# First three iterations of the far-tile loop written out for every engine, with the start-up loads in another order

## The diff under test

All four engines that compute, except GpSimd, and the load queue get a hand-written order for what comes ahead of iteration 3 of the loop over far tiles; the loops start at 3 (the load queue's at 2) where they started at 0. No operation is added or dropped, and no buffer is moved.

- Loads: pieces 3 to 7 of `w_ada` now stand ahead of `wlr` and of token tile 1 (`load_xt(1)`); the key weights come earlier; each `load_bias` stands ahead of the loads of rows (`load_xr`) and of statistics that it followed.
- TensorE: the turning of the shift row is in two halves; the scale columns are interleaved with the shift rows; the keys of tile 0 are computed in pieces (1, 1, 3 and 3 of the 8 blocks of the inner dimension) between `gate_logits(0)`, `low_rank(1)` and the rest of `key_shift`; `low_rank(1)` stands ahead of most of the keys of tile 0; the far products of tile pair 0 start after the keys of tile 2.
- ScalarE and VectorE: splits of key weights, statistics and the steps of the decays in an order that answers to TensorE's; `norm_xt(1)` and `split_h(1)` come behind the scale; the low part of `wlr_own` is computed later, and TensorE's `low_rank(0)` waits for one `wlr_ready` where it waited for two.

The diff, with moved and unchanged definitions left out:

```diff
...
             load_stats(1)
             load_ada(2)
             load_xt(0)
-            load_ada(3)
-            load_ada(4)
+            for n in range(3, 2 * 4):
+                load_ada(n)
             sp.dma_start(wlr_in[:, :, :], wlr_d).then_inc(wlr_loaded, 16)
-            load_ada(5)
+            load_wk(0)
             load_xt(1)
-            load_ada(6)
-            load_ada(7)
             load_gk(0)
-            load_bias(0)
-            load_stats(2)
-            load_wk(0)
             load_wk(1)
             load_wk(2)
             load_wk(3)
+            load_stats(2)
+            load_bias(0)
+            load_xt(2)
+            load_xr(0)
+            load_gk(1)
             load_stats(3)
-            load_xr(0)
+            load_xt(3)
             load_stats(4)
-            for it in range(ROUNDS):
+            load_xr(1)
+            load_bias(1)
+            load_stats(5)
+            load_stats(6)
+            for it in range(2, ROUNDS):
                 if it == FAR:
                     sp.wait_ge(k_done, FAR)
...
                     load_chunk(2)
                 if it % 2 == 0 and it // 2 + 1 < SLOTS + 1:
                     load_gk(it // 2 + 1)
-                if 1 <= it < FAR:
+                if it % 2 and it // 2 + 1 < SLOTS:
+                    load_bias(it // 2 + 1)
+                if it < FAR:
                     load_xr(it)
                 if it + 5 < TILES:
                     load_stats(it + 5)
-                if it % 2 and it // 2 + 1 < SLOTS:
-                    load_bias(it // 2 + 1)
             load_gk(SLOTS + 1)
             for n in range(3, len(CHUNKS)):
                 if CHUNKS[n] == ("pin", 0):
...
                                      start=(k == 0), stop=(k == KT - 1))
                 last.then_inc(ada_rowed, 1)
-            def turn_shift():
-                for k in range(KT):
-                    pe.wait_ge(row_copied, k // 4 + 1)
+            def turn_shift(half):
+                pe.wait_ge(row_copied, half + 1)
+                for k in range(4 * half, 4 * half + 4):
                     last = pe.matmul(ps[:, S_BANK, k:k + 1], shift_row[0:1, P * k:P * k + P], one_col[0:1, :], start=True, stop=True)
                 last.then_inc(shift_turned, 1)
...
             def low_rank(t):
                 pe.wait_ge(h_ready, t + 1)
                 if t == 0:
-                    pe.wait_ge(wlr_ready, 2)
+                    pe.wait_ge(wlr_ready, 1)
                 else:
                     pe.wait_ge(lr_ready, t)
                 halves = ps[:, R_BANK, 0:2 * P].rearrange("p (a b) -> p a b", a=2)
...
                     last = pe.matmul(halves, wlr[:, k, :], h_both[t % 2][:, :, k, :], start=(k == 0), stop=(k == KT - 1))
                 last.then_inc(lr_done, 1)
-            def keys(t):
+            def keys_of(t, tiles):
                 bank = ps[:, K_BANK[t % 2]]
-                if t >= 2:
-                    pe.wait_ge(kd_ready, t - 1)
-                for k in range(KT):
+                for k in tiles:
                     if t == 0:
                         pe.wait_ge(wk_ready, k + 1)
                     pe.matmul(bank, h_hi[t % 2][:, k, :], wk_hi[:, k, :], start=(k == 0), stop=False)
                     pe.matmul(bank, h_hi[t % 2][:, k, :], wk_lo[:, k, :], start=False, stop=False)
                     pe.matmul(bank, h_lo[t % 2][:, k, :], wk_hi[:, k, :], start=False, stop=False)
+            def keys(t, tiles=range(KT)):
+                if t >= 2:
+                    pe.wait_ge(kd_ready, t - 1)
+                keys_of(t, tiles)
+                bank = ps[:, K_BANK[t % 2]]
                 if t == 0:
                     pe.wait_ge(k_shift_ready, 1)
                     pe.wait_ge(consts_made, 7)
...
                 pe.wait_ge(h_ready, FAR + UN)
                 pe.wait_ge(lr_ready, FAR)
+                pe.wait_ge(wlr_ready, 2)
                 for k in range(KT):
                     pe.matmul(ps[:, R_BANK, 256:512], wlr_own[:, k, :], h_own_hi[:, k, 0:OWN], start=(k == 0), stop=False)
                     last = pe.matmul(ps[:, R_BANK, 256:512], wlr_own[:, k, :], h_own_lo[:, k, 0:OWN], start=False, stop=(k == KT - 1))
...
             spread_rstd(0)
             scale_column(0)
             shift_part_row(1)
-            spread_rstd(1)
             scale_column(1)
             shift_part_row(2)
+            scale_column(2)
+            turn_shift(0)
             shift_part_row(3)
-            turn_shift()
-            scale_column(2)
+            spread_rstd(1)
             scale_column(3)
+            turn_shift(1)
             low_rank_shift()
             key_shift(range(2))
             low_rank(0)
+            keys_of(0, range(1))
+            gate_logits(0)
+            keys_of(0, range(1, 2))
+            low_rank(1)
             key_shift(range(2, 4))
-            for it in range(FAR):
+            keys_of(0, range(2, 5))
+            key_shift(range(4, KT))
+            spread_rstd(2)
+            keys(0, range(5, KT))
+            gate_logits(1)
+            suffix(0)
+            keys(1)
+            low_rank(2)
+            spread_rstd(3)
+            pe.wait_ge(kd_ready, 1)
+            keys_of(2, range(4))
+            suffix(1)
+            gate_logits(2)
+            keys(2, range(4, KT))
+            low_rank(3)
+            for n in m_behind(2):
+                far_product(n)
+            spread_rstd(4)
+            for it in range(3, FAR):
                 for n in m_before(it):
                     far_product(n)
-                if it % 2 == 0 and it >= 2:
+                if it % 2 == 0:
                     suffix(it - 1)
                 gate_logits(it)
-                if it == 0:
-                    key_shift(range(4, KT))
                 if it % 2:
                     suffix(it - 1)
                 keys(it)
...
                     act.wait_ge(k_shift_done, 3)
                 act.activation(kw_hi[t % KW][:, :], dec[t % 2][:, :], ACT.Copy).then_inc(kw_hi_ready, 1)
-            sum_squares(0)
-            sum_squares(1)
-            split_h(0)
-            act.wait_ge(wlr_loaded, 16)
-            act.activation(wlr_own[:, :, :], wlr_in[:, :, :], ACT.Copy).then_inc(wlr_hi_ready, 1)
-            split_h(1)
-            for i in range(2):
-                act.wait_ge(ada_rowed, 2 * i + 2)
-                act.activation(shift_row[0:1, 512 * i:512 * i + 512], ps[0:1, M_BANK[i + 1]], ACT.Copy).then_inc(row_copied, 1)
-                if i == 0:
-                    split_gk(0)
-            sum_squares(2)
-            act.wait_ge(lr_shift_done, 1)
-            act.activation(lr_shift[:, :], ps[:, M_BANK[2], 0:1], ACT.Copy).then_inc(lr_shift_ready, 1)
-            act.wait_ge(wlr_multiplied, 1)
-            act.activation(wlr[:, :, :], wlr_scaled[:, :, :], ACT.Copy).then_inc(wlr_hi_ready, 1)
             def split_wk(tiles):
                 for k in tiles:
                     act.wait_ge(wk_loaded[k // 2], 16)
                     act.activation(wk_hi[:, k, :], wk_in[:, k, :], ACT.Copy, scale=h_scale[:, k:k + 1]).then_inc(wk_hi_ready, 1)
-            split_wk(range(2))
-            sum_squares(3)
-            act.wait_ge(lr_shift_ready, 1)
             def split_half(n, i):
...
                     act.wait_ge(suffix_done, t)
                 act.activation(la_hi[t % 2][:, :], la[t % 2][:, :], ACT.Copy).then_inc(la_hi_ready, 1)
+            def copy_shift(i):
+                act.wait_ge(ada_rowed, 2 * i + 2)
+                act.activation(shift_row[0:1, 512 * i:512 * i + 512], ps[0:1, M_BANK[i + 1]], ACT.Copy).then_inc(row_copied, 1)
+            sum_squares(0)
+            sum_squares(1)
+            split_h(0)
+            copy_shift(0)
+            copy_shift(1)
+            act.wait_ge(wlr_loaded, 16)
+            act.activation(wlr_own[:, :, :], wlr_in[:, :, :], ACT.Copy).then_inc(wlr_hi_ready, 1)
+            act.wait_ge(scale_step, 2)
+            split_wk(range(2))
+            act.wait_ge(wlr_multiplied, 1)
+            act.activation(wlr[:, :, :], wlr_scaled[:, :, :], ACT.Copy).then_inc(wlr_hi_ready, 1)
+            split_gk(0)
+            act.wait_ge(lr_shift_done, 1)
+            act.activation(lr_shift[:, :], ps[:, M_BANK[2], 0:1], ACT.Copy).then_inc(lr_shift_ready, 1)
+            split_wk(range(2, 3))
+            split_h(1)
+            act.wait_ge(lr_shift_ready, 1)
             low_rank_hi(0)
-            split_wk(range(2, KT))
+            split_wk(range(3, 5))
+            sum_squares(2)
+            log_abs(0)
+            split_wk(range(5, 6))
+            log_exp(0)
+            split_wk(range(6, 7))
+            log_ln(0)
+            split_wk(range(7, KT))
+            low_rank_hi(1)
+            log_hi(0)
+            sum_squares(3)
+            split_xn(0)
             act.wait_ge(k_shift_done, 3)
             act.activation(k_shift[:, :], ps[:, M_BANK[1]], ACT.Copy).then_inc(k_shift_hi, 1)
-            for it in range(FAR - 1):
+            split_h(2)
+            log_abs(1)
```

(118 more changed lines are left out.)

## The computation

```python
def rms_norm(x, g):
    xf = x.astype(jnp.float32)
    xf = xf * lax.rsqrt(jnp.mean(xf * xf, axis=-1, keepdims=True) + RMS_EPS)
    return (xf * g.astype(jnp.float32)).astype(x.dtype)
...
        ada = jax.nn.silu(c) @ w_ada[l] + b_ada[l]              # 1024 -> 3072
        shift, scale, gate = jnp.split(ada[:, None, :], 3, axis=-1)
        h = rms_norm(x, g_pre[l]) * (1.0 + scale) + shift
        proj = h @ w_in[l]
...
        la_f = (jax.nn.log_sigmoid((lr_f @ gk_up_fwd[l] + gk_bias_fwd[l]).astype(jnp.float32)) / GLA_GATE_NORMALIZER).reshape(b, s, GLA_HEADS, GLA_HEAD_K)
        la_b = (jax.nn.log_sigmoid((lr_b @ gk_up_bwd[l] + gk_bias_bwd[l]).astype(jnp.float32)) / GLA_GATE_NORMALIZER).reshape(b, s, GLA_HEADS, GLA_HEAD_K)
...
    cum = jnp.cumsum(la, axis=2)
    k_end = k * jnp.exp(cum[:, :, -1:] - cum)
    chunk_kv = jnp.einsum('bnjhd,bnjhv->nbhdv', k_end, v)
```

## The kernel as it stood

| | before |
|---|---|
| time, median of 3 runs (lowest, highest) | 590.48 us (588.66, 601.77) |
| the profiled execution: its own time | 592.0 us |
| its span on the slowest core (all cores) | 590.4 us (582.6 to 590.4) |
| TensorE matmuls busy | 534.0 us, 90% of the span |
| VectorE, ScalarE, GpSimd busy | 426.9, 326.7 and 225.4 us |
| share of TensorE in the chain that ended last | 68% |
| mean granted TensorE clock, slowest core | 0.962 |

### Its profile

The page is one execution under the profiler, slowest core; times in us unless marked ns, Lnnn a source line. Parts: engine busy times, 40 slices in busy tenths (PEclk is TensorE's granted clock), DMA queues, the critical chain, the costliest instruction groups (busy, mean ns, idle before and its releaser), DMA issues.

```text
span 590.4 us, 10434 instructions; the slowest of 8 cores (582.6 to 590.4 us)
## 1 busy us (share of the span) xinstructions
PE 534.0 (90%) x3364; PEld 468.9 (79%) x3364; DVE 426.9 (72%) x572; ACT 326.7 (55%) x504; POOL 225.4 (38%) x159
## 2 busy tenths in 40 slices
PE   2779887999999999977989889998999997999995
PEld 0337675878787878766689889998999997999995
DVE  0564657989898989768798986656555689759665
ACT  2224554858686868592666652345666544434352
POOL 1006002455463636465870742692000446724000
PEclk9786997999999999989999998999999998999998
DMA  7996343434342433362243323443433683695501
GB/s 221 332 344 198 102 140 109 140 113 142 108 144 107 143 108 113 113 230 72 71 137 130 129 72 122 165 154 133 143 97 118 215 286 131 235 336 226 209 7 72
DMA packets 19829, 91.03 MB, mean 154 GB/s; under 512 B 3248, under 2 KB 3248, under 8 KB 12992
## 3 DMA queue, kind: packets, MB, share of 16 engines
q1 hardware_dynamic: 18912, 85.12, 42.0%
q0 software_dynamic: 576, 4.19, 2.1%
q10 hardware_dynamic: 288, 1.05, 0.6%
HBM read 89.30 MB, written 1.05 MB: 153 GB/s over the span
## 4 chain that ended last, share of the span: by engine, by line
PE 68%; DVE 11%; issue 6%; ACT 6%; DMA 5%; SPq 1%; DVEq 1%; ACTq 0%
PE ps L693 11%; PE ps L695 10%; PE ps L694 10%; PE ps L672 4%; DMA ada_w<-ada 4%; PE ps L628 4%; PE ps L627 4%; PE ps L629 4%; PE ps L674 4%; PE ps L673 4%; DVE w_lo L1448 2%; PE ps L617 2%; PE ps L596 1%; DVE m_lo L1553 1%; PE ps L852 1%
## 5 line engine op out<-in xcount | busy, mean ns | idle before, releaser
L1448 DVE TENSOR_TENSOR w_lo<-stage,w_hi 128x1024 fp32r<-128x1024 f32 x82 | 130.8, 1620 | 43.5 <-ACT w_hi L1037 43.5
L1037 ACT ACTIVATE w_hi<-stage 128x1024 fp32r<-128x1024 f32 x82 | 85.3, 1056 | 101.8 <-PE ps L695 94.3
L693 PE MATMUL ps<-h_own_hi,w_hi 128*128 128x256 f32 (+1 forms) x384 | 110.8, 288 | 7.1 <-DVE w_lo L1448 6.3
L1895 POOL TENSOR_TENSOR m_sum<-m_sum,m_part 128x512 f32<-128x512 f32 x56 | 74.3, 1339 | 95.5 <-ACT m_part L1049 95.4
L695 PE MATMUL ps<-h_own_hi,w_lo 128*128 128x256 f32 (+1 forms) x384 | 109.0, 284 | 0.0
L694 PE MATMUL ps<-h_own_lo,w_hi 128*128 128x256 f32 (+1 forms) x384 | 109.0, 284 | 0.0
L693 PEld LDWEIGHTS ps<-h_own_hi,w_hi 128*128 128x128 f32 x384 | 73.1, 190 | 8.5 <-issue 8.4
L694 PEld LDWEIGHTS ps<-h_own_lo,w_hi 128*128 128x128 f32 x384 | 72.9, 190 | 0.3 <-issue 0.2
L695 PEld LDWEIGHTS ps<-h_own_hi,w_lo 128*128 128x128 f32 x384 | 73.1, 190 | 0.0
L672 PE MATMUL ps<-kw_hi,xn_hi 128*128 128x512 f32 x112 | 47.3, 423 | 11.5 <-ACT m_part L1049 5.3
L1049 ACT ACTIVATE m_part<-ps,scale_bwd 128x512 f32<-128x512 f32 x56 | 38.2, 682 | 29.4 <-DVE m_sum L1463 25.3
(11 more groups left out here) (262 smaller groups left out, 1408.7 us busy)
## 6 DMA issues: line engine op xcount, KB each, us to landing
stage<-chunks SPq DMA_DIRECT2D x41, 1024.0 KB, 5.5
xs<-xr SPq DMA_DIRECT2D x17, 512.0 KB, 4.9
ada_w<-ada SPq DMA_DIRECT2D x8, 1024.0 KB, 15.0
xt<-xt SPq DMA_DIRECT2D x16, 512.0 KB, 6.3
xr_s<-xr SPq DMA_DIRECT2D x13, 512.0 KB, 3.7
gate_w<-ada POOLq DMA_DIRECT2D x4, 1024.0 KB, 7.3
gk_in<-gk SPq DMA_DIRECT2D x9, 256.0 KB, 6.4
wk_in<-wk SPq DMA_DIRECT2D x4, 512.0 KB, 21.1
```

The lines of the kernel that those rows point to most:

```text
L693: pe.matmul(bank, lhs[0], rhs[0], start=first, stop=False)
L1037: act.activation(w_hi[w_slot(n)][:, :, cols], stage[n % STAGES][:, :, cols], ACT.Copy).then_inc(chunk_hi, 1)
L1448: dve.tensor_tensor(w_lo[w_slot(n)][:, :, cols], stage[n % STAGES][:, :, cols], w_hi[w_slot(n)][:, :, cols].bitcast(F32), ALU.subtract).th ...
L1895: pool.tensor_tensor(m_sum[1][:, c, :], m_sum[1][:, c, :], m_part[n % 2][:, :], ALU.add).then_inc(m_bwd_added, 1)
```

## Forecast, written ahead of the run

Bounds in turn: w_ada loads until about 43 us, TensorE at a 0.67 clock, then TensorE's gaps until about 100 us. 590.5 - 3.1 - 5 - 2 + 2 = 582.4, rounded to 582.5 us, range 576 to 588.5.

## Timing with the edit

Run time went down by 1.0%.

| | before | after |
|---|---|---|
| time, median (lowest, highest) | 590.48 us (588.66, 601.77), 3 runs | 584.47 us (582.09, 628.05), 7 runs |
| ratio of times | | 0.990, 95% interval 0.988 to 0.992 |
| profiled execution: its own time, its span (all cores) | 592.0, 590.4 us (582.6 to 590.4) | 584.47, 582.9 us (575.8 to 582.9) |
| TensorE matmuls busy | 534.0 us | 527.9 us |

The kernel is 1.0% faster, an estimate of 5.9 us on 590.48. Four more executions of the kernel before, taken beside the changed one, took 601.57 to 630.78 us (all seven: median 601.77 us); the ratio rests on two of the seven, 590.48 and 588.66 us, and on five of the changed kernel's seven.

What follows compares the result with a forecast made beforehand.

Steps and rivals of the forecast that it cites:

- The pieces of w_ada come 3.1 us sooner: Start loads: w_ada's pieces no longer wait behind wlr and tile 1, two 0.5 MB loads; scale 3.1 us sooner.
- 5 of the 7.7 us of waits for kw_lo and diag come back with the bias and the later products: TensorE's waits put down to the late bias, 4.1 us for kw_lo and 3.6 us for diag: 5 us back.
- 2 us of the waits for lr_split, the split low-rank product, come back: TensorE's 4.0 us of waits between low_rank and gate_logits, where pieces of keys now stand: 2 us back.
- 2 us of new waits: Tile 0's keys wait block by block for VectorE, which also norms and splits tile 1: 2 us added.
- The clock was counted as nothing: Stretches at a granted clock of 0.66 or 0.67 may move or stay: nothing counted, only the range widened.

## Review

### Why the prediction had the direction right and the size wrong

The forecast was 582.5 us, 8.0 us off 590.48; the measured ratio of 0.990 is 5.9 us (4.7 to 7.1 by its interval), so the direction was right and the gain was set too high. That the sum came this near is in part luck: the sum missed by 2.1 us, one of its terms by more than 4 us, and others missed the other way.

The main cause of what was measured, as medians over the cores of when tile 3's keys end (105.0 us before, 99.0 us after; all that follows takes the same 141 us to tile 13's keys): the new start of the kernel (the pieces of w_ada ahead of other loads, and the engines' new order up to the scale) is 2.7 us of it (with that alone they end at 102.3 us), the earlier load of gk_bias is 2.9 us (start and bias together: 99.4 us), and writing out the order of tiles 0 to 2, most of the change's lines, is 0.4 us, which can't be told from nothing. By the times alone this split isn't settled: the kernel with start and bias took 0.997 of before, with an interval of 0.990 to 1.004. It rests on the positions in one trace of each kernel, which vary by up to 1.7 us between executions.

Step by step:

- *The pieces of w_ada come 3.1 us sooner.* Right. With the old loads put back in the changed kernel the scale and everything behind it came 3.0 to 3.2 us later. The scale came 5.4 us sooner in all. VectorE ended its sums over the last piece 3.4 us sooner (42.8 to 39.4 us, median of the cores), and the way from there to the scale fell from 4.6 to 2.4 us, which the forecast left out; whether by the engines' new order or by TensorE's clock was not separated. It also took the lead to stay whole. With the start alone the way from the scale to the end of tile 0's keys grew from 19.4 to 21.5 us; among others TensorE now stands 1.2 us for h_shift, which is computed behind the scale.
- *5 of the 7.7 us of waits for kw_lo and diag come back with the bias and the later products.* (kw_lo is the low part of the decayed keys, diag the matrix by which TensorE spreads a tile's norm over the partitions.) This step failed, in two ways. First, only the 4.1 us for kw_lo followed the late bias. The 3.6 us for diag, which the forecast put down to the norm of tile 4, lay before 21 us, at the norm of the first tile, and on the slowest core after it is 5.0 us there. TensorE of the kernel before:

```profile
20.93 0.77 PE L607 MATMUL ps<-diag,ones 128*128 128x128 f32 x2 [3.65 <-DVE diag L1354]
...
93.51 0.77 PE L672 MATMUL ps<-kw_hi,xn_hi 128*128 128x512 f32 x1 [4.11 <-DVE kw_lo L1380]
```

  Second, what the early bias gave was taken back. The bias by itself is 2.9 us on top of the new start. In the changed kernel the stretch from tile 2's to tile 3's keys, where the wait for kw_lo lay, went only from 18.1 to 17.4 us by the median of the cores and not at all by their mean (18.0 to 18.1 us), while the kernel before with one line moved for the bias took 14.4 us for it. The change put a new wait where the old one had been: ScalarE computes the squares of tile 6 ahead of m_part (the far products that it scales and takes out of PSUM), and their load starts only after the squares of tile 5. In the changed kernel, on the slowest core:

```profile
83.52 1.04 ACT L967 ACTIVATE squares<-xs 128x1024 bf16<-128x1024 f32 x1
...
90.60 1.06 ACT L967 ACTIVATE squares<-xs 128x1024 bf16<-128x1024 f32 x1 [4.69 <-DMA xs<-xr]
91.56 0.19 ACT L967 ACTIVATION_READ_ACCUMULATOR squares<-xs 128x1 f32 x1
91.65 1.25 ACT L1056 ACTIVATE m_part<-ps,scale_bwd 128x512 f32<-128x512 f32 x2
```

  ScalarE stands 4.69 us, and TensorE 3.3 us for m_part. With those squares moved behind m_part and tile 4's load moved ahead of the statistics, the stretch took 15.7 to 15.8 us on all eight cores and tile 3's keys ended 2.9 us sooner still. The load of tile 4 alone gave 0.5 us of the stretch (16.9 us), less than the cores differ, and the squares on top of it 1.1 us; the squares were not moved alone.
- *2 us of the waits for lr_split, the split low-rank product, come back.* Too low, 3.0 us came back on the slowest core (4.0 to 1.0 us). The written-out order pays here: the ways from tile 0's to tile 1's keys and from there to tile 2's fell from 11.8 to 6.6 and from 9.8 to 8.0 us. Of the first, an estimate of 1 us (the low-rank product's eight matmuls took 1.18 us) is work that only moved ahead of tile 0's keys.
- *2 us of new waits.* Too low, and only half of the place. In tile 0 there are 3.3 us on the slowest core (diag 1.6, h_shift 1.2, k_shift 0.5), besides what is left of lr_split. Beside the kernel with start and bias and the old loop, the written-out order is 2.7 us longer from the scale to tile 0's keys and 2.6 us longer from tile 2's to tile 3's, 3.9 and 2.4 us shorter between them. That is why it is worth nearly nothing as a sum: what it saves in tiles 1 and 2 is lost again in tiles 0 and 3. It need not be so: with the squares and the load of tile 4 put right, the written-out order ends tile 3's keys at 96.1 us, 3.3 us ahead of the old loop with start and bias (whose own load of tile 4 was not moved).
- *The clock was counted as nothing.* Between 41 and 61 us the mean granted clock, as the median of the cores, rose from 0.74 to 0.91, which works against tile 0's new waits. The mean mixes the two levels, 1.2 and 2.4 GHz. Before, TensorE went into the stretch from the gap of 3.31 us for w_ada; after, it was busy for 9.5 to 11.0 of the 11 us ahead of it, where it had been for 6.8 to 8.5. How much of the gain the clock made was not separated. In the stretch from tile 2's to tile 3's keys the clock makes a long wait dearer: it was 0.84 to 0.91 on the cores where TensorE had waited longest (four before, after 3.2 to 4.1 us for kw_lo; three after, after 2.7 to 3.3 us for m_part), and the stretch took 19.1 to 21.0 us there, against 15.9 to 18.0 us on the cores at 1.00. With the bias line moved in the kernel before, and with squares and tile 4's load moved in the changed one, it was 1.00 on all cores.

The Trainium skill, in "Perfetto Trace Analysis", section "Identifying Performance Opportunities", advises to look for the gaps on the engine that is to be made faster, to find the semaphore that each waits for and the instruction that will set it. The traces here agree with it as far as it was carried to the end: TensorE's 3.3 us for m_part lead to ScalarE's order, and from there to a load that had not been issued. The forecast did this for the old gaps without looking when each of them lay, and not at all for the new order of ScalarE and of the loads.

### What to carry to other kernels

A hand-written order for several engines has to be read for what each engine now waits for ahead of the instruction that others need; here one early statistic, whose load hangs on a single buffer, and one load behind it cost 1.6 us of one stretch and 2.9 us at tile 3's keys, about what the early bias gave. Before an order is written out for every engine, move the one late load alone: here a single line was worth 2.9 us, and the new order of tiles 0 to 2, as it was written, no more than two executions differ (0.4 us). Sum up waits only after looking when each lies: a total over 105 us joined a wait at 21 us to a cause at 88 us. Compare positions of one recurring instruction over all cores: they told steps of about 3 us apart where the intervals of the experiments' whole times were mostly 4 us and more to either side.

### What the runs showed of the hardware that was not expected

- The same start-up code takes different times on the cores of one execution, and most of it is not the loads: in the kernel before VectorE had summed up the last piece of `w_ada` at 42.1 to 43.3 us on all cores, but the scale came at 44.9 to 47.9 us. TensorE's 16 matmuls of the last shift row took 3.61 us on core 7, at a granted clock of 1.00, and 5.30 us on core 1, where it was 0.50 between 38 and 40 us and 0.87 between 40 and 42 us.
- The same wait differs between cores of one execution. Tile 4's load was issued within 2.9 us on all cores of the changed kernel (82.5 to 85.4 us), yet VectorE waited for it 0.8 to 1.0 us on cores 1, 2 and 7, and 3.1 to 3.6 us on cores 0, 4 and 6; with that load and the squares moved as told above, the stretch from tile 2's to tile 3's keys had the same length on all eight (15.7 to 15.8 us).
